# Two prompt blocks attend between the sample pieces of a hybrid decoder layer, with smaller page rings

## The chip, the cores and the metric

The kernel runs on one core of a Trainium2 chip. The metric is the device time of one execution in microseconds.

## The reference

One decoder layer for a prompt of 1024 tokens and for 8 samples with 8 tokens each, with the same weights (float32): a half FFN, a mixer (attention and a short convolution), another half FFN, a gated embedding and a norm. The change lies in the attention of the mixer, which picks at most 256 keys per token with an indexer and attends over these alone:

```
def indexer_select(iq, iw, ik, qpos, topk):
    logits = jnp.einsum('bthd,bld->bthl', iq, ik) * (IDX_DIM ** -0.5)
    score = jnp.einsum('bth,bthl->btl', w, jax.nn.relu(logits))
    score = jnp.where(adm[None], score, -jnp.inf)
    _, idx = lax.top_k(score, topk)
...
def gqa_attend(q, k_sel, v_sel, valid):
    s = jnp.einsum('btngd,btknd->btngk', qg, k_sel) * (HEAD_DIM ** -0.5)
    s = jnp.where(valid[:, :, None, None, :], s, -jnp.inf)
    p = jax.nn.softmax(s, axis=-1)
    o = jnp.einsum('btngk,btknd->btngd', p, v_sel)
```

The prompt attends in 8 blocks of 128 tokens over its own keys; block b sees 128 (b + 1) keys. In blocks 0 and 1 every admissible key is taken, since there are no more than 256; only blocks 2 to 7 need a search for the 256th score. A sample attends over 4096 keys and values in paged caches, and its own 8 new ones.

## The kernel before

The tokens are three chunks, two of 288 tokens (group a: the 64 sample tokens and prompt blocks 0 to 3) and one of 512 (group b: blocks 4 to 7). `Plan.order` writes one list of events for the whole program. Each engine walks this one list and does what it has for each event, in order, and waits on semaphores for the others. `weave` puts groups of events behind the products of a main sequence: group k of n comes behind product k * spots / n.

The main sequence here is `one_chunk(0)`, the first FFN of chunk 2: 22 gate and 22 up tiles with four product pieces of six matmuls each (`split_mm`, L1590 to L1592: high and low halves of a float32 product), and on every second up tile four quarters of a down-projection (`down`, 12 matmuls each; VectorE adds the result to `xb`, L1228), so 4 of 16 product pieces stand beside one. Into its product pieces from number 62 on are woven:

- 77 groups of `samples`. A step q is one of 36: four pairs of samples, each with eight key tiles and the new keys. `kq` (logits into PSUM bank 5, L1824 the mask, L1829 the keys) stands in group 2q; VectorE empties the bank with a running maximum (L1532). `ex` (ScalarE's exponential) stands in 2q + 1, `vt` (transposes into bank 6, L1838; ScalarE copies them to `PTs`, L1053) in 2q + 3, `vp` (values into bank 7, L1858; VectorE adds them to `sofar`, L1549) in 2q + 4. `vo` (a transposed sum into bank 6, copied by VectorE to `turned`) closes each pair.
- In every second of these groups one step of the bitwise search of the 256th score of blocks 2 and 3 (`bt`, L1295, VectorE).
- 49 groups of `prompt(BLOCKS[0])`: blocks 0 to 3 with eight units (heads) each. A unit has `qk` (logits into bank 5; VectorE adds the mask and takes the maximum, L1484, and ScalarE the exponential, L1028), one group later `ptr` (transposes into bank 6, L1789, copied by ScalarE to `PT_a`, L1040), and every second unit `pv` for a pair (values and, beside them, the inverse sums into bank 7, L1807 and L1810; VectorE copies and multiplies, L1523 and L1525). For the inverse sums ScalarE writes a diagonal matrix `dg` (L1037) from VectorE's reciprocal (L1514) before it copies the transposes.
- 1 empty group and 8 of `mixed`, 135 groups in all over 112 product pieces.

Blocks 4 to 7 do the same later, in the second FFN of chunks 0 and 1, with `PT_b` and the `prompt` groups.

The sample's key and value tiles (512 KB each, 32 of each kind) are loaded by SP from `kv_flat` into rings of three slots for keys (L749) and four for values (L756). SP gathers the pages into `kv_flat` before that (L740), and it also loads the weights (L662), all in the order of the list; a key load waits until the logits of the step that held its slot are done, a value load for the values of that step.

Of the kernel before, what the change touches and what calls it, by code (L numbers as in the profile page):

```python
# [11 lines left out]
NS = NB * DT  # L12
# [28 lines left out]
K_RING, V_RING = 3, 4  # L41
# [65 lines left out]
class Plan:  # L107
# [285 lines left out]
    def number(self):  # L393
# [7 lines left out]
        for e in self.events:  # L401
# [18 lines left out]
            elif kind == "d":  # L420
                for m in (2 * e[4], 2 * e[4] + 1):
                    add("down", *e[1:4], m)
            elif kind == "sq":
                add("sq", *e[1:])
                if e[3]:
                    add("ssq", *e[1:])
            elif kind == "scale":
                add("scale", *e[1:])
                if e[1] < 4:
                    add("xn_hi", *e[1:])  # L430
                    if e[3] in POOL_LO:
                        add("xn_pool", *e[1:])
                    if e[3] in DVE_LO:
                        add("xn_dve", *e[1:3], DVE_LO[e[3]])
            else:
                add(kind, *e[1:])
                if kind == "pv":
                    add("dg", *e[1:])
                    if e[2] % 2 == 1:
                        add("o", *e[1:])  # L440


def program(nc, t_in, t_out, x_spill, idx_flat, kv_flat):
# [5 lines left out]
    with ctx:  # L449
# [20 lines left out]
        dg = at("dg", [128, 2, 128], f32, 4704)  # L470
# [65 lines left out]
        hits = {2: at("hits2", [128, 384], bf16, XNA + 35712), 3: at("hits3", [128, 512], bf16, XNA + 35712),  # L536
# [3 lines left out]
        equal = [at("equal_a", [128, 512], bf16, XNA + 17152), at("equal_b", [128, 1024], bf16, FREE + 13312)]  # L540
        ties = [at("ties_a", [128, 512], fp16, XNA + 18176), at("ties_b", [128, 1024], fp16, XNB + 28928)]
# [11 lines left out]
        above = at("above", [128, HW], bf16, XNA + 8192)  # L553
        cum = at("cum", [128, HW], fp16, XNA + 12320)
        Sa = [at(f"Sa{s}", [128, 512], f32, FREE + 2048 * s) for s in range(2)]
        qs = at("qs", [128, 4, 128], f32, XNA + 29184)
        sofar = at("sofar", [128, 128], f32, XNA + 31232)
        s_nb, s_fade, s_l = [at(name, [128, LAST + 1], f32, XNA + 31744 + 256 * i) for i, name in enumerate(("s_nb", "s_fade", "s_l"))]
        joined, turned = [at(name, [128, 128], f32, XNA + 33280 + 512 * i) for i, name in enumerate(("joined", "turned"))]
        new_f = at("new_f", [128, NB, DT], f32, XNA + 35328)  # L560
        mask_new = at("mask_new", [128, NS], bf16, XNA + 35584)

        pages = at("pages", [128, 57, 128], f32, XNA)
        k_tile, v_tile = (lambda n: 33 + 8 * (n % K_RING)), (lambda n: 8 * (n % V_RING))
# [47 lines left out]
        qk_done, smax_done, max_step, nb_done, exp_done, ri_done, dg_done = sem("qk_done"), sem("smax_done"), sem("max_step"), sem("nb_done"), sem("exp_done"), sem("ri_done"), sem("dg_done")  # L612
# [37 lines left out]
        def _(sp):  # L650
# [100 lines left out]
            def value_load(k):  # L751
                if k == 2:
                    sp.wait_ge(smask_ready, 1)
# [88 lines left out]
        def _(act):  # L842
# [165 lines left out]
            def queries(b, half):  # L1008
                g = group(b)
                if b == 0:  # L1010
                    act.wait_ge(s_pv, total("vp"))
# [67 lines left out]
        def _(dve):  # L1079
# [296 lines left out]
            def number_ties(b):  # L1376
                i, t, e, ti = choice_of(b)
                if b == 2:
                    dve.wait_ge(s_o, 4)
# [128 lines left out]
            def inverse(b, r, i):  # L1508
# [4 lines left out]
                wait(dve, dg_done, u - 2)  # L1513
# [70 lines left out]
        def _(pe):  # L1584
# [179 lines left out]

            def logits(b, r, i):
                g, half, tile, h = group(b), r // 4, r // 2 % 2, r % 2
                o, k = qk_pieces(b)[i]
                if r % 4 == 0 and i == 0:
# [3 lines left out]
                    if b == 0:  # L1772
                        pe.wait_ge(s_evac, total("kq"))
                wait(pe, smax_done, n("qk", b, r, i) - 1)
# [3 lines left out]
            def transposes(b, r, i):  # L1778
                g, q = group(b), n("ptr", b, r, i)
                o, k = page_groups(b)[i]  # L1780
                if r == 0 and i == 0 and b in (0, 4):
                    if b == 0:
                        pe.wait_ge(s_o, 4)
                    else:
                        pe.wait_ge(xnf_done, n("scale", 2, 1, KT - 1))
                pe.wait_ge(exp_done, n("pv", b, r))
                wait(pe, pt_done, q - 1)
# [4 lines left out]
            def attend(b, r):  # L1792
# [5 lines left out]
                if r % 2 == 0:  # L1798
                    wait(pe, o_done, n("o", b, r + 1) - 1)
# [8 lines left out]
                for h in range(2):  # L1808
                    rows = q_rows(r - 1 + h)[0]
                    mm(ps[rows, 7, c0 + 128:c0 + 256], ones[:, 0:64], dg[:, h, :], start=True, stop=True).then_inc(pv_done, 1)  # L1810

            def sample_qk(q):
# [6 lines left out]
                wait(pe, s_evac, q)  # L1819
# [12 lines left out]
            def sample_transposes(q):  # L1832
                pe.wait_ge(s_exp, q + 1)
                wait(pe, s_pt, q)
                wait(pe, s_copied, turns[0])
# [7 lines left out]
            def sample_values(q):  # L1843
                p, c = divmod(q, STEPS)
                pe.wait_ge(s_pt, q + 1)
                wait(pe, s_ov, q)
# [15 lines left out]
            turns, before_turn, evicted = [0], {}, 0  # L1862
            for e in events:
                if e[0] == "vt":
                    evicted = n(*e)
                elif e[0] == "vo":
                    before_turn[e[1]] = evicted

            def sample_turn(p):
                pe.wait_ge(s_joined, p + 1)  # L1870
                pe.wait_ge(s_pt, before_turn[p])
                transpose(ps[:, 6, 0:128], joined[:, :], ident[:, 0, :]).then_inc(s_turned, 1)
                turns[0] = p + 1
# [87 lines left out]
```

## Time and profile before

| | us |
|---|---|
| median of 3 runs (2510.67 to 2518.96) | 2514.05 |
| the profiled execution | 2514.1 |
| its span, first to last instruction | 2512.3 |
| TensorE (PE) busy, share of the span | 2373.0, 94% |
| VectorE (DVE) busy | 1216.6, 48% |
| ScalarE (ACT) busy | 1100.5, 44% |
| GpSimd (POOL) busy | 913.7, 36% |

TensorE is busy nearly all the time; the page's chain of work that ended last lies on it for 74% of the span. What a change can win is TensorE's idle time and, where its clock was granted at the lower level, its slow time; both are read by stage.

### The profile page before, as it was taken

How to read it: one execution, taken by the hardware profiler on the slowest of the kernel's cores; microseconds unless marked ns; L12 is line 12 of the kernel's file. 1: busy time of each engine (PE TensorE's matmuls, PEld its weight loads, DVE VectorE, ACT ScalarE, POOL GpSimd, SP SyncE). 2: the span in 40 equal slices, each digit the busy share in tenths (PEclk: the TensorE clock that was granted, in tenths of full speed). 3: DMA queues.
4: the chain of work that ended last, by engine and by line, in shares of the span. 5: the costliest groups of instructions: out<-in, count | busy, mean ns of one | idle time of the engine just before them, and what ended most of it. 6: DMA issues, size and time to landing. Idle time of an engine off the chain costs nothing.

```text
span 2512.3 us, 39752 instructions
## 1 busy us (share of the span) xinstructions
PE 2373.0 (94%) x14790; PEld 2080.1 (83%) x14790; DVE 1216.6 (48%) x3033; ACT 1100.5 (44%) x1860; POOL 913.7 (36%) x449
## 2 busy tenths in 40 slices
PE   6999999989999999889999988899999999999998
PEld 6999999867886676667876988788999988888887
DVE  3232223534777776644556677674342423322344
ACT  4223222643553444456463546765652333322432
POOL 5334333413443222223443422223224545544441
PEclk9999999999999999889999999999999999999999
DMA  5333244564656765111421211112123222322222
GB/s 187 98 115 115 95 138 160 195 203 136 216 169 214 227 193 168 67 49 65 145 95 68 94 59 51 51 51 69 67 68 107 86 93 98 103 102 92 94 83 80
DMA packets 162243, 286.85 MB, mean 114 GB/s; under 512 B 16129, under 2 KB 102402, under 8 KB 157954
## 3 DMA queue, kind: packets, MB, share of 16 engines
q1 hardware_dynamic: 159360, 280.58, 33.8%
q10 hardware_dynamic: 2690, 3.72, 0.4%
q8 instruction: 118, 1.93, 0.3%
q14 instruction: 75, 0.61, 0.1%
HBM read 273.90 MB, written 52.29 MB: 130 GB/s over the span
## 4 chain that ended last, share of the span: by engine, by line
PE 74%; DVE 10%; ACT 6%; issue 4%; DMA 2%; POOL 2%; DVEq 1%; ACTq 0%; SPq 0%
PE ps L1590 22%; PE ps L1592 21%; PE ps L1591 21%; PE ps L1807 1%; PE ps L1858 1%; PE ps L1789 1%; PE ps L1829 1%; ACT w_hi L873 1%; DMA raw<-in_w_gu 1%; DVE ps L1127 1%; POOL d_lo L799 1%; PE ps L1725 1%; POOL w_lo L799 1%; ACT L918 1%; PE ps L1838 1%
## 5 line engine op out<-in xcount | busy, mean ns | idle before, releaser
L799 POOL TENSOR_TENSOR w_lo<-raw,w_hi 128x1024 fp32r<-128x1024 f32 x250 | 601.5, 2407 | 1039.2 <-ACT w_hi L873 1038.7
L1590 PE MATMUL ps<-xna_hi,w_hi 128*128 128x288 f32 x2000 | 602.7, 301 | 16.0 <-DVE xna_lo L1115 5.1
L1591 PE MATMUL ps<-xna_lo,w_hi 128*128 128x288 f32 x2000 | 594.4, 297 | 0.0
L1592 PE MATMUL ps<-xna_hi,w_lo 128*128 128x288 f32 x2000 | 594.3, 297 | 0.0
L1590 PEld LDWEIGHTS ps<-xna_hi,w_hi 128*128 128x128 f32 x2000 | 381.5, 191 | 29.2 <-issue 13.6
L1590 PE MATMUL ps<-xnb_hi,w_hi 128*128 128x512 f32 x1000 | 402.1, 402 | 0.0
L1592 PE MATMUL ps<-xnb_hi,w_lo 128*128 128x512 f32 x1000 | 392.9, 393 | 0.0
L1591 PE MATMUL ps<-xnb_lo,w_hi 128*128 128x512 f32 x1000 | 392.3, 392 | 0.0
L1591 PEld LDWEIGHTS ps<-xna_lo,w_hi 128*128 128x128 f32 x2000 | 381.3, 191 | 0.3
L1592 PEld LDWEIGHTS ps<-xna_hi,w_lo 128*128 128x128 f32 x2000 | 380.5, 190 | 0.0
L799 POOL TENSOR_TENSOR d_lo<-raw,d_hi 128x1024 fp32r<-128x1024 f32 x90 | 218.3, 2427 | 438.5 <-ACT d_hi L873 438.4
L873 ACT ACTIVATE w_hi<-raw 128x1024 fp32r<-128x1024 f32 x250 | 263.2, 1054 | 131.1 <-DMA raw<-in_w_gu 113.6
L1228 DVE SCALAR_TENSOR_TENSOR xa<-ps,xa 128x288 f32<-128x288 f32 x352 | 155.1, 454 | 184.5 <-PE ps L1592 183.6
L1590 PEld LDWEIGHTS ps<-xnb_hi,w_hi 128*128 128x128 f32 x1000 | 190.1, 190 | 51.0 <-issue 13.9
L1590 PE MATMUL ps<-ha_hi,d_hi 128*128 128x288 f32 x704 | 214.4, 305 | 18.1 <-DVE xa L1228 16.2
L1592 PEld LDWEIGHTS ps<-xnb_hi,w_lo 128*128 128x128 f32 x1000 | 189.4, 189 | 40.9
L1591 PEld LDWEIGHTS ps<-xnb_lo,w_hi 128*128 128x128 f32 x1000 | 189.9, 190 | 36.7
L1591 PE MATMUL ps<-ha_lo,d_hi 128*128 128x288 f32 x704 | 209.5, 298 | 0.0
L1592 PE MATMUL ps<-ha_hi,d_lo 128*128 128x288 f32 x704 | 209.5, 298 | 0.0
L1228 DVE SCALAR_TENSOR_TENSOR xb<-ps,xb 128x512 f32<-128x512 f32 x176 | 120.1, 690 | 171.7 <-PE ps L1592 170.5
L873 ACT ACTIVATE d_hi<-raw 128x1024 fp32r<-128x1024 f32 x90 | 94.8, 1054 | 175.8 <-PE ps L1592 167.5
L1590 PEld LDWEIGHTS ps<-ha_hi,d_hi 128*128 128x128 f32 x704 | 134.0, 190 | 22.8 <-DVE xa L1228 20.3
(313 smaller groups left out, 3482.8 us busy)
## 6 DMA issues: line engine op xcount, KB each, us to landing
raw<-in_w_gu SPq DMA_DIRECT2D x176, 512.0 KB, 3.5
raw<-in_w_d SPq DMA_DIRECT2D x88, 512.0 KB, 3.5
raw<-in_w_ring SPq DMA_DIRECT2D x74, 512.0 KB, 3.5
kv_flat<-in_vk_pages SPq DMA_DIRECT2D x256, 128.0 KB, 3.1
pages<-kv_flat SPq DMA_DIRECT2D x64, 512.0 KB, 5.4
idx_flat<-in_idx_pages SPq DMA_DIRECT2D x256, 32.0 KB, 2.3
idxp<-idx_flat SPq DMA_DIRECT2D x8, 1024.0 KB, 7.3
x_spill<-xa SPq DMA_DIRECT2D x4, 576.0 KB, 4.3
```

Source lines behind the costliest of these rows:

```text
L799: g_.tensor_tensor(lo[slot][:, :, :], raw[l % 2][:, :, :], hi[slot][:, :, :].bitcast(f32), ALU.subtract).then_inc(lo_done, 1)
L873: A(hi[slot][:, :, :], raw[l % 2][:, :, :], ACT.Copy).then_inc(hi_done, 1)
L918: A(silu[g][:, own(c)], z, ACT.Silu).then_inc(silu_done, 1)
L1127: v.tensor_tensor(z, silu[g][:, own(c)], z, ALU.mult).then_inc(hmul_done, 1)
L1228: v.scalar_tensor_tensor(out=x[g][:, m, own(c)], in0=ps[:, 3 + (i - 1) % 2, 0:CH[c][1]], scalar=0.5, in1=x[g][:, m, own(c)], op0=ALU.mult, ...
L1590: mm(out, shi, mhi, start=first, stop=False)
L1591: mm(out, shi, mlo, start=False, stop=False)
L1592: return mm(out, slo, mhi, start=False, stop=last)
L1725: mm(ps[:, 3 + q % 2, 0:k], iqT[g][p0:p0 + 64, h // 2, lcol(b):lcol(b) + 128], ikT[p0:p0 + 64, o:o + k], start=True, stop=True).then_inc(i ...
L1789: last = transpose(ps[:, 6, 128 * j:128 * j + 128], Sx[g][r % 2][:, 128 * (o + j):128 * (o + j) + 128], ident[:, 0, :])
L1807: mm(ps[rows, 7, c0:c0 + 128], V[:, j, rows], PT[g][h][:, j, :], start=j == 0, stop=j == b)
L1829: last = mm(ps[64 * b:64 * b + 64, 5, 0:k], qs[:, p, 64 * b:64 * b + 64], keys, start=False, stop=True, skip_group_check=True)
```

## The change

`samples` now carries blocks 0 and 1 as well, as 16 units i: `qk` in group 7 + 4i, `ptr` in group 10 + 4i, the `pv` of a pair in every second group 7 + 4i ahead of the `qk`. After the samples only blocks 2 and 3 follow, as 25 groups; so there are 77 + 25 + 1 + 8 = 111 groups over 112 product pieces. The last search steps of blocks 2 and 3 (`room`, `ties`, `pick`) stand in the samples' last groups. The prompt's buffers now lie beside the pages and not in their place; both rings have two slots. In SP's order a key load now stands behind the value load of the same group, two steps ahead of its use (before: three steps ahead, the values four). A bank of PSUM is handed over by the last reader's semaphore, whichever kind of piece came before. The diagonals are gone: the matmul takes the reciprocal itself, broadcast to 64 columns, as stationary operand and the identity as the moving one.

```diff
-K_RING, V_RING = 3, 4
+K_RING, V_RING = 2, 2
...
-        for k in range(3, 32):
-            put(2 * step_of(k - 3), 5, ("kl", k))
         for k in range(2, 32):
-            put(2 * max(step_of(k) - 2, 0), 6, ("vl", k))
-        groups = [[("kl", 0)], [("vl", 0)], [("kl", 1)], [("vl", 1), ("kl", 2)]]
+            put(2 * step_of(k - K_RING), 6, ("kl", k))
+            put(2 * step_of(k - V_RING) + 4, 5, ("vl", k))
+        for i, e in enumerate((("qb", 0, 0), ("ql", 0, 0), ("qb", 0, 1), ("ql", 0, 1))):
+            put(1 + i, 6, e)
+        units = [(b, r) for b in range(2) for r in range(8)]
+        for i in range(18):
+            first = 7 + 4 * i
+            if i > 2 and i % 2:
+                put(first, -2, ("pv", *units[i - 3]))
+                put(first, -1, ("pv", *units[i - 2]))
+            if i < 16:
+                put(first, 0, ("qk", *units[i], 0))
+            if 0 < i < 17:
+                put(first + 3, 3.5, ("ptr", *units[i - 1], 0))
+            if i in (4, 8):
+                put(first + 1, 6, ("qb", 1, i // 8))
+                put(first + 2, 6, ("ql", 1, i // 8))
+        groups = [[("kl", 0)], [("vl", 0)], [("kl", 1)], [("vl", 1)]]
...
-        units = self.prompt(BLOCKS[0])
-        units[3].append(("room", "A"))
-        for i, e in enumerate((("ties", 2), ("pick", 2), ("ties", 3), ("pick", 3))):
-            units[5 + 3 * i].append(e)
+        for i, e in enumerate((("room", "A"), ("ties", 2), ("pick", 2), ("ties", 3), ("pick", 3))):
+            groups[66 + 2 * i].append(e)
+        units = self.prompt(BLOCKS[0][2:])
...
-                if i == 0:
-                    u = n("pv", b, r)
-                    act.wait_ge(ri_done, u)
-                    wait(act, pv_done, u - 2)
-                    A(dg[:, r % 2, :], ident[:, 0, :], ACT.Copy, scale=ri[:, r % 2:r % 2 + 1]).then_inc(dg_done, 1)
...
+            def bank_for(bank, read, value):
+
+                if bank in last_reader:
+                    pe.wait_ge(*last_reader[bank])
+                last_reader[bank] = (read, value)
...
-                pe.wait_ge(dg_done, n("dg", b, r))
+                pe.wait_ge(ri_done, n("pv", b, r))
...
-                    mm(ps[rows, 7, c0 + 128:c0 + 256], ones[:, 0:64], dg[:, h, :], start=True, stop=True).then_inc(pv_done, 1)
+                    mm(ps[rows, 7, c0 + 128:c0 + 256], ri[:, h:h + 1].to_broadcast([128, 64]), ident[:, 0, :], start=True, stop=True).then_inc(pv_done, 1)
```

On TensorE, a step in the middle of the samples before: values of one step (`PTs`), a product piece, transposes (`Sa`), then the next logits, here without the product's later matmuls.

```order
L1858 MATMUL ps<-pages,PTs_121 64x128 [waits v_loaded2,s_ov,s_pt]
L1858 MATMUL ps<-pages,PTs_121 64x128 x7
L1590 MATMUL ps<-xnb_hi,w_hi_66 128x512 [waits lo_done,silu_done]
...
L1838 MATMUL ps<-ident,Sa_183 128x128 [waits s_pt,s_exp]
L1838 MATMUL ps<-ident,Sa_183 128x128 x3
L1824 MATMUL ps<-smask,sel_51 64x512 [waits s_evac]
```

The same place in the changed kernel (its L1861 is L1858 of before, L1793 L1789, L1811 L1807, L1782 L1775, L1828 L1824); `small` holds the reciprocals.

```order
L1861 MATMUL ps<-pages,PTs_121 64x128 [waits v_loaded1,s_ov,s_pt]
L1861 MATMUL ps<-pages,PTs_121 64x128 x7
L1793 MATMUL ps<-ident,Sx_a_162 128x128 [waits s_pt,exp_done]
...
L1811 MATMUL ps<-PT_a_165,V 64x128 [waits pt_done,ri_done,s_ov,si_evac]
L1811 MATMUL ps<-PT_a_166,V 64x128
L1814 MATMUL ps<-ident,small 64x128 x2
L1782 MATMUL ps<-kT_115,qb_hi_169 128x128 [waits s_evac]
L1783 MATMUL ps<-kT_115,qb_lo_173 128x128
L1843 MATMUL ps<-ident,Sa_181 64x128 [waits pt_done,s_exp]
...
L1828 MATMUL ps<-smask,sel_51 64x512 [waits smax_done]
```

Between sample pieces now stand a unit's transposes, the values of a pair and the logits of the next unit, and the sample logits wait for the prompt's maximum (`smax_done`) where they waited for their own (`s_evac`).

On SP, in the middle of the samples, before:

```order
L749 DMA pages<-kv_flat 128x8x128 [waits s_mm]
L756 DMA pages<-kv_flat 128x8x128 [waits s_pv]
L662 DMA raw_65<-in_w_gu 128x1024 [waits lo_done]
L749 DMA pages<-kv_flat 128x8x128 [waits s_mm]
L756 DMA pages<-kv_flat 128x8x128 [waits s_pv]
L749 DMA pages<-kv_flat 128x8x128 [waits s_mm]
```

and now:

```order
L764 DMA pages<-kv_flat 128x8x128 [waits s_pv]
L759 DMA pages<-kv_flat 128x8x128 [waits s_mm]
L672 DMA raw_63<-in_w_gu 128x1024 [waits lo_done]
L764 DMA pages<-kv_flat 128x8x128 [waits s_pv]
L759 DMA pages<-kv_flat 128x8x128 [waits s_mm,kv_gathered2]
```

The value load (L764, which waits for a step's values) has come ahead of the key load (L759), and the weight loads stay behind both.

## Rows read from the trace of the kernel before

**Rows 1.** Windows: us, busy time by engine (instructions), clock, DMA share, GB/s
```profile
786.00:1018.00 232.00, 228.38 (x1465) 162.05 (x1466) 159.54 (x508) 106.38 (x204) 59.51 (x25) 0.99 0.69 204
1018.00:1100.00 82.00, 65.12 (x292) 50.51 (x291) 42.32 (x124) 40.86 (x98) 16.98 (x7) 0.79 0.15 52
1100.00:1182.00 82.00, 75.28 (x464) 59.64 (x463) 35.11 (x109) 45.96 (x93) 17.49 (x8) 1.00 0.13 46
```
**Rows 2.** Waits of PE, 1018 to 1100: us in total, times, longest
```profile
PE ps L1775 <- DVE small L1484: 6.0, 5, 2.1
PE ps L1789 <- ACT PT_a L1040: 4.6, 2, 3.8
```
**Rows 3.** Timeline of PE, 1018 to 1100: start, duration, instruction
```profile
1026.40 0.63 PE L1591 MATMUL ps<-xnb_lo,w_hi 128*128 128x512 f32 x1
1026.83 0.63 PE L1592 MATMUL ps<-xnb_hi,w_lo 128*128 128x512 f32 x1
...
1037.57 0.39 PE L1590 MATMUL ps<-xnb_hi,w_hi 128*128 128x512 f32 x1
1037.80 0.39 PE L1591 MATMUL ps<-xnb_lo,w_hi 128*128 128x512 f32 x1
...
1093.60 0.63 PE L1592 MATMUL ps<-xnb_hi,w_lo 128*128 128x512 f32 x1
```
**Rows 4.** Timeline of PE, one sample step from 911 us on
```profile
911.08 0.41 PE L1824 MATMUL ps<-smask,sel 128*64 128x512 bf16 x2
...
912.18 1.04 PE L1858 MATMUL ps<-pages,PTs 128*64 128x128 f32 x16
...
913.15 0.50 PE L1590 MATMUL ps<-xnb_hi,w_hi 128*128 128x512 f32 x1
...
916.57 0.41 PE L1824 MATMUL ps<-smask,sel 128*64 128x512 bf16 x2
```
**Rows 5.** Timeline of VectorE and ScalarE in the same step
```profile
914.78 0.69 DVE L1532 TENSOR_SCALAR_CACHE_REDUCE Sa<-ps 128x512 f32<-128x512 f32 x1 [0.17 <-issue]
...
915.28 0.60 ACT L1053 ACTIVATE PTs<-ps 128x512 f32<-128x512 f32 x1 [2.61 <-PE ps L1838]
...
916.03 0.60 DVE L1295 TENSOR_SCALAR_CACHE_REDUCE hits<-score,small_i 128x384 bf16<-128x384 f32 x1
...
918.37 0.69 DVE L1532 TENSOR_SCALAR_CACHE_REDUCE Sa<-ps 128x512 f32<-128x512 f32 x1 [0.17 <-issue]
```
**Rows 6.** Groups by form, 1018 to 1182: busy us, mean ns, idle before
```profile
L1028 ACT ACTIVATE Sx_a<-Sx_a,small 128x256 f32<-128x256 f32 x8 | 4.0, 505 | 12.9 <-DVE small L1493 12.9
L1484 DVE CUSTOM_DVE_ANT_0 Sx_a<-ps,score 128x256 f32<-128x256 f32 x8 | 3.4, 424 | 9.5 <-PE ps L1776 8.9 <-issue 0.5
L1523 DVE COPY inv_a<-ps 128x128 f32<-128x128 f32 x16 | 4.7, 292 | 9.7 <-PE ps L1810 9.5
L1525 DVE TENSOR_TENSOR attn_a<-ps,inv_a 128x128 f32<-128x128 f32 x16 | 4.7, 292 | 0.5
```
**Rows 7.** Waits of PE, 786 to 1018: us in total, times, longest
```profile
PE ps L1838 <- DVE turned L1563: 2.0, 2, 1.4
```
**Rows 8.** The tile `pages`: ns min/median/max of an issue; last line: landing
```profile
L749 SPq DMA_DIRECT2D pages<-kv_flat x32: 359/360/1713, 670.2 to 973.9; - x32
L756 SPq DMA_DIRECT2D pages<-kv_flat x32: 359/472/1919, 674.9 to 980.3; - x32
...
DMA to landing us min/median/max: 3.9/5.4/7.7
```
**Rows 9.** Lines L1037, L1810, L1697: ns min/median/max, first and last start
```profile
L1037 ACT ACTIVATE dg<-ident,small x64: 384/401/403, 1027.3 to 1861.5; 128x128 f32<-128x128 f32 x64
...
L1810 PE MATMUL ps<-dg,ones x128: 272/273/421, 1031.1 to 1868.5; 128*64 128x128 f32 x128
...
L1697 PE MATMUL ps<-ident,rstd x100: 270/275/582, 16.2 to 2504.8; 128*128 128x128 f32 x100
```
**Rows 10.** Waits of PE, 1490 to 1880 (blocks 4 to 7)
```profile
PE ps L1789 <- ACT PT_b L1040: 10.2, 10, 2.0
...
PE ps L1807 <- issue: 5.7, 7, 1.5
```

More of the change, by code:

```diff
@@ L436, in number @@
                 add(kind, *e[1:])
[L437 to L440, printed above, removed]
+                if kind == "pv" and e[2] % 2 == 1:
+                    add("o", *e[1:])
 def program(nc, t_in, t_out, x_spill, idx_flat, kv_flat):
@@ L539, in program @@
         late_hits = {4: at("hits4_late", [128, 640], bf16, XNB + 25088), 5: at("hits5_late", [128, 768], bf16, XNB + 26368)}
-        equal = [at("equal_a", [128, 512], bf16, XNA + 17152), at("equal_b", [128, 1024], bf16, FREE + 13312)]
-        ties = [at("ties_a", [128, 512], fp16, XNA + 18176), at("ties_b", [128, 1024], fp16, XNB + 28928)]
+        equal = [at("equal_a", [128, 512], bf16, FREE + 6400), at("equal_b", [128, 1024], bf16, FREE + 13312)]
+        ties = [at("ties_a", [128, 512], fp16, FREE + 7424), at("ties_b", [128, 1024], fp16, XNB + 28928)]
         Sx = [[at(f"Sx_a{s}", [128, 512], f32, XNA + 2048 * s) for s in range(2)], [at(f"Sx_b{s}", [128, 1024], f32, XNB + 4096 * s) for s in range(2)]]
@@ L550, in program @@
         inv = [at("inv_a", [128, 128], f32, XNA + 16384), at("inv_b", [128, 128], f32, XNB + 24576)]
-        above = at("above", [128, HW], bf16, XNA + 8192)
-        cum = at("cum", [128, HW], fp16, XNA + 12320)
+        above = at("above", [128, HW], bf16, XNA)
+        cum = at("cum", [128, HW], fp16, XNA + 4128)
         Sa = [at(f"Sa{s}", [128, 512], f32, FREE + 2048 * s) for s in range(2)]
[L556 to L564, printed above, removed]
+        qs = at("qs", [128, 4, 128], f32, XNA + 16896)
+        sofar = at("sofar", [128, 128], f32, XNA + 18944)
+        s_nb, s_fade, s_l = [at(name, [128, LAST + 1], f32, FREE + 4096 + 256 * i) for i, name in enumerate(("s_nb", "s_fade", "s_l"))]
+        joined, turned = [at(name, [128, 128], f32, FREE + 4864 + 512 * i) for i, name in enumerate(("joined", "turned"))]
+        new_f = at("new_f", [128, NB, DT], f32, FREE + 5888)
+        mask_new = at("mask_new", [128, NS], bf16, FREE + 6144)
+        pages = at("pages", [128, 8 * (V_RING + K_RING), 128], f32, XNA + 19456)
+        k_tile, v_tile = (lambda n: 8 * (V_RING + n % K_RING)), (lambda n: 8 * (n % V_RING))
         slot_of = lambda tile: pages[:, tile:tile + 8, :].rearrange("p (b r) n -> p b (r n)", b=2)
@@ L1010, in queries @@
                 if b == 0:
-                    act.wait_ge(s_pv, total("vp"))
+                    act.wait_ge(smask_ready, 1)
                 act.wait_ge(prod_done, last_in[g] + 1)
@@ L1512, in inverse @@
                 dve.wait_ge(exp_done, u)
-                wait(dve, dg_done, u - 2)
+                wait(dve, pv_done, u - 2)
                 v.reciprocal(ri[:, s:s + 1], rs[:, s:s + 1]).then_inc(ri_done, 1)
@@ L1763, in values @@
                 last.then_inc(v_t, 1)
+            last_reader = {}
+            def bank_for(bank, read, value):
+                if bank in last_reader:
+                    pe.wait_ge(*last_reader[bank])
+                last_reader[bank] = (read, value)
             def logits(b, r, i):
@@ L1771, in logits @@
                     pe.wait_ge(v_copied, g + 2)
-                    if b == 0:
-                        pe.wait_ge(s_evac, total("kq"))
-                wait(pe, smax_done, n("qk", b, r, i) - 1)
+                bank_for(5, smax_done, n("qk", b, r, i))
                 mm(ps[:, 5, 0:k], qb_hi[g][half][:, h, tile, :], kT[h][:, o:o + k], start=True, stop=False)
@@ L1780, in transposes @@
                 o, k = page_groups(b)[i]
[L1781 to L1785, printed above, removed]
+                if r == 0 and i == 0 and b == 4:
+                    pe.wait_ge(xnf_done, n("scale", 2, 1, KT - 1))
                 pe.wait_ge(exp_done, n("pv", b, r))
-                wait(pe, pt_done, q - 1)
+                bank_for(6, pt_done, q)
                 for j in range(k):
@@ L1798, in attend @@
                 if r % 2 == 0:
-                    wait(pe, o_done, n("o", b, r + 1) - 1)
+                    bank_for(7, o_done, n("o", b, r + 1))
                     return
                 pe.wait_ge(pt_done, n("ptr", b, r, len(page_groups(b)) - 1))
-                pe.wait_ge(dg_done, n("dg", b, r))
+                pe.wait_ge(ri_done, n("pv", b, r))
                 c0 = 256 * (tile % 2)
@@ L1818, in sample_qk @@
                     pe.wait_ge(v_copied, 2)
-                wait(pe, s_evac, q)
+                bank_for(5, s_evac, q + 1)
                 half, k, key = (c // 4, 512, 8 * p + c) if c < 8 else (1, NS, None)
@@ L1833, in sample_transposes @@
                 pe.wait_ge(s_exp, q + 1)
-                wait(pe, s_pt, q)
-                wait(pe, s_copied, turns[0])
+                bank_for(6, s_pt, q + 1)
                 if q % STEPS < 8:
@@ L1845, in sample_values @@
                 pe.wait_ge(s_pt, q + 1)
-                wait(pe, s_ov, q)
+                bank_for(7, s_ov, q + 1)
                 if q == 0:
@@ L1860, in sample_values @@
                 last.then_inc(s_pv, 1)
[L1862 to L1867, printed above, removed]
             def sample_turn(p):
                 pe.wait_ge(s_joined, p + 1)
-                pe.wait_ge(s_pt, before_turn[p])
+                bank_for(6, s_copied, p + 1)
                 transpose(ps[:, 6, 0:128], joined[:, :], ident[:, 0, :]).then_inc(s_turned, 1)
-                turns[0] = p + 1
             does = {"begin": begin, "p": product, "d": down, "sums": sums, "spread": spread, "iw": head_weights, "wm": head_matrix,
```

9 lines of the change are left out of this document (2 added, 7 removed).

## The prediction

> **What bounds the kernel now.** I read the windows by stage first, then who TensorE waited for in the stage with the most idle time, then single matmuls in the timeline. Times are of the profiled execution: span 2512.3 us, 2514.1 us with the 1.8 us around it, which is also the median of the runs (2514.05), so the sum below is made against 2514.1.
>
> The change lives in the second half of the first FFN of chunk 2, where TensorE is the engine with work in hand all the time, so only its idle time and its clock can be won. The windows [rows 1] split it in three. While the sample pieces run (786 to 1018 us) TensorE is busy 228.4 of 232 us: 3.6 us idle. While prompt blocks 0 and 1 attend (1018 to 1100) it is busy 65.1 of 82 us, 16.9 us idle, and the granted clock is 0.79. While blocks 2 and 3 attend (1100 to 1182) it idles 6.7 us at clock 1.00. The bad stretch is thus the one with the small blocks: their matmuls are too short to cover the chain from logits over VectorE and ScalarE back to TensorE. The waits of that stretch say the same: TensorE waited for the masked maximum (L1484), which empties bank 5, and for the PT copy (L1040) [rows 2]. Half of the stretch's clock loss shows in single matmuls: the same 512-column product starts every 0.23 us at the level of 2.4 GHz and every 0.43 us at 1.2 GHz [rows 3]; around each fall of the clock TensorE did short matmuls with waits of up to 2.1 and 3.8 us between them [rows 2].
>
> **Moving blocks 0 and 1: what it removes.** The stretch 1018 to 1100 as such goes. Its 16 units (8 per block) have to be done elsewhere, but its stalls are not carried along by themselves: 16.9 us of idle time, and the slow clock. For the clock the lower bound is the 34 products of 512 columns that ran at the slow level (the last at 1093.60, [rows 3]), 34 x 0.20 = 7 us; the upper bound is all that is missing, 0.21 x 82 = 17 us, of which about 8 lie in idle time already counted. I take 10, as it is nearest to the lower bound plus the short matmuls of the same stretches. Together 27 us (24 to 34).
>
> **What the new place costs.** The weave now spreads 111 groups over 112 products where it spread 135, so each sample group gets a product of its own (before, some two groups shared one). In the trace a sample step (logits, values, product, transposes, product) takes 5.5 us from logits to logits [rows 4]. A prompt unit now comes every two steps: its logits stand one group after sample logits and one before the next, all in bank 5; likewise its transposes in bank 6 and its values in bank 7. So each bank must be emptied within one group, where sample pieces had two.
>
> Worked through for a unit without a down-projection beside it. TensorE: sample logits 1.1 us, values 1.0, one product 1.4 (912.18 less 911.08, 913.15 less 912.18, and six matmuls of 0.23) [rows 3, 4]; the unit's logits and, in every second unit, the values of a pair, 0.2 and 0.6; sample transposes 0.4; another product 1.4. The next sample logits would start 5.6 us (6.2 with the pair) after the first. VectorE in that time: maximum of the sample logits and its scalar, done some 1.0 us after them; the running sum after the values; then one step of the block 2 and 3 search, which holds it from 916.03 to 918.2, 2.2 us [rows 5]; then, with the pair, the copy and product of 0.29 us each, then L1484, 0.42 [rows 6]. That ends about 5.8 us (6.4) after the start: 0.2 to 0.3 us late. ScalarE then does the unit's exponential, 0.5 us, ahead of the sample's PT copy, 0.6 us [rows 5, 6], and the sample's values wait again some 0.3 us. So 0.6 us per unit, more where VectorE lags: in the trace it began emptying the sample logits 2.6 us after they were done (914.78 against 912.18) and nobody noticed. 4 of 16 units have down-projections beside them, which leave 2.7 us more per group: they stall nothing. 12 x 0.6 = 7 us. Twice a sample's transposed sum (L1868 of the new kernel) stands directly before a unit's transposes in bank 6, with no product between; the same copy of `turned` cost up to 1.4 us with one between [rows 7], so 1.5 us each, 3 us.
>
> **The rings.** Keys of step q+2 may be loaded only when step q's logits are through. SP comes to the value load first, which waits for the values (2.1 us after the logits began), issues it in 0.47 us, then the key load in 0.36: 2.9 us. A load lands 5.4 us after issue in the median, 7.7 at most [rows 8]. That is 8.3 us, 10.6 at worst, against two steps of 5.5 us and the 0.2 us until keys are read: 11.2 us. Normally hidden with 2.9 us to spare; early on, page gathers share the queue and a few loads will come late: 3 us (0 to 37, see the rivals). Weight loads queued behind these waits on SP were behind the same kind of wait before. Sum of the new place: 7 + 3 + 3 = 13 us, from 0 (all covered, as the samples' 3.6 us of today suggest) to 27 (each unit loses what it lost in its old place).
>
> The rule that speaks against this part is in the Trainium skill, Perfetto Trace Analysis, section Optimizing Tensor Performance (Matmuls): independent matmul groups should rotate through different PSUM banks, so that emptying one overlaps the next. [...]
>
> **Blocks 2 and 3** keep their units, now with one product per group instead of 0.83. Of 6.7 us idle I take 2 off (from 3 worse, for the pipeline's fresh start at block 2, to 5 better).
>
> **No diagonals.** 64 ScalarE instructions of 0.40 us go [rows 9], 32 of them in blocks 4 to 7, together with their wait for VectorE's reciprocal, which stood ahead of the PT copy on ScalarE. TensorE's matmuls stay as many: with the reciprocal as the broadcast stationary operand and the identity moving, as in L1697, which takes 275 ns against 273 [rows 9]: nothing. In blocks 4 to 7 TensorE waited 10 times for the PT copy, 10.2 us, and 5.7 us in 7 gaps before the values [rows 10]; 17 x 0.4 would be 7 us, but some of those gaps end in something else a moment later. I take 4 (0 to 8).
>
> **Sum:** 27 - 13 + 2 + 4 = 20 us, 2514.1 - 20 = 2494 us.
>
> **Rivals.**
> 1. The shared banks take back the whole gain: each moved unit loses 1.7 us (27 / 16) as before. For it: VectorE was already 2.6 us behind [rows 4, 5]; one round of its sample work takes 3.6 us (914.78 to 918.37) of the step's 5.5, and a unit adds 1 to 1.5 us to every second round, gated by TensorE's results, so it may never catch up between down-projections. Against: TensorE's products of 1.4 us stand between all turns. 2514.1 - 2 - 4 = 2508 us, within what can be told from no change (0.3%, 7.5 us). Chance 0.17.
> 2. Slower: the two-slot rings become the bound. The loop logits, values, value load, key load, landing, logits takes 2.9 us plus the landing for two steps, and there are 15 such pairs. From a landing of 11.2 - 2.9 = 8.3 us on, each further microsecond costs 15 us; it outweighs the gain of 20 from 9.7 us on. With twice today's median, 10.8 us, it costs 37 us: 2494 + 37 = 2531 us. For it: the maximum of 7.7 us is near, and DMA was 69% busy in the stage [rows 1, 8]. Against: the same bytes now have 13 products and 16 units more time, and fewer loads are in flight. Chance 0.10.
> 3. Nearly everything is covered: only the rings' 3 us are lost, blocks 2 and 3 give 3 and the diagonals 7: 27 - 3 + 3 + 7 = 34, 2480 us. Chance 0.14.
>
> **How the numbers follow.** The forecast has 0.59. Faster by over 0.3%: the forecast, rival 3 and a sliver of rival 1, 0.74; within 0.3%: most of rival 1 and the forecast's worst end, 0.15; slower: rival 2, 0.11. The range goes from 2479, just under rival 3, to 2513: this leaves out rival 2 and the best half of rival 3's surroundings, under 2 in 10.
>
> **What would show it.** In the new profile: the stretch with blocks 0 and 1 gone and the stage after the samples at clock 1.00; TensorE idle 12 to 20 us while the samples run, its waits naming L1484's and L1532's successors (bank 5), the PT copies and `turned`, hardly the pages; no `dg` instructions, and the PT_b waits near 6 us instead of 10.2. A clock under 0.95 in the sample stage, or waits for pages of over 10 us, would prove the sum wrong; so would blocks 4 to 7 unchanged for the 4 us.

## The result and the profile after

| | before | after |
|---|---|---|
| median, us | 2514.93 (4 runs, 2510.67 to 2518.96) | 2475.09 (4 runs, 2472.73 to 2477.16) |
| the profiled execution; its span | 2514.1; 2512.3 | 2474.76; 2473.0 |
| ratio of the times | | 0.9847 [0.983, 0.9863] |

The changed kernel is 1.5% faster: 39 us in the profiled execution where 20 were forecast. 2475 lies 4 us below the range. The sign and the place of the gain were right; what the new place would cost, and what the clock would give back, were not.

Where the time went is read best from two whole stages, each cut at the same instructions in both kernels: stage A from the first sample logits to the first transposes of blocks 4 to 7, stage B from there to the last of these transposes. The columns are those of [rows 1]. Before:

```profile
786.00:1512.70 726.70, 682.37 (x4032) 543.49 (x4033) 448.55 (x1228) 364.00 (x689) 233.92 (x109) 0.97 0.38 119
1512.70:1863.20 350.50, 318.93 (x2513) 302.29 (x2514) 194.22 (x604) 221.67 (x364) 88.82 (x37) 0.98 0.16 56
```

After:

```profile
783.80:1475.10 691.30, 667.83 (x4032) 532.94 (x4032) 428.35 (x1228) 349.76 (x655) 233.86 (x109) 0.99 0.41 125
1475.10:1822.70 347.60, 315.64 (x2513) 299.40 (x2514) 194.00 (x604) 212.59 (x332) 88.78 (x37) 0.99 0.17 57
```

Stage A is 35.4 us shorter, stage B 2.9. What lies before A is 2.2 us shorter, what follows B 1.2 longer (650.3 against 649.1): together the 39.3 us of the spans. (The 2.2 say little: stage A starts anywhere between 783.0 and 788.4 us in the runs below.) TensorE runs the same 4032 matmuls in stage A, so its columns split the 35.4. Idle time (stage less busy) fell from 44.3 to 23.5 us, by 20.9. Busy time fell from 682.4 to 667.8, by 14.5, and nearly all of that is the clock. In the stretch of blocks 0 and 1 TensorE's clock was at the lower of its two levels in four spells before:

```profile
1024.90:1035.10 10.20, 8.68 (x29) 6.67 (x30) 4.68 (x19) 5.22 (x17) 1.30 (x1) 0.50 0.15 53
1055.60:1062.40 6.80, 6.03 (x21) 4.67 (x22) 4.18 (x15) 4.61 (x13) 0.08 (x2) 0.50 0.23 80
1069.30:1079.50 10.20, 6.45 (x29) 5.04 (x29) 2.29 (x12) 6.19 (x14) 2.35 (x1) 0.50 0.14 51
1089.70:1096.50 6.80, 5.96 (x28) 4.55 (x27) 1.98 (x11) 2.69 (x10) 2.14 (x1) 0.50 0.24 80
```

These are 34.0 us, and TensorE was busy in 27.1 of them. Four more spells elsewhere in stage A make it 40.4 busy us at the lower level; after the change there are 12.7 in all. At half the clock, half of such time is lost (estimate): 20.2 us before and 6.4 after, which is 13.8 of the 14.5. The windows that answer to [rows 1] agree:

```profile
784.00:1049.00 265.00, 260.27 (x1676) 187.36 (x1673) 175.22 (x612) 127.92 (x266) 64.98 (x28) 1.00 0.63 187
1049.00:1130.00 81.00, 76.71 (x473) 60.28 (x472) 39.80 (x119) 51.47 (x93) 26.81 (x12) 1.00 0.22 72
```

The stretch of 82 us at clock 0.79 has no counterpart. The sample stage carries 16 units more and idles 4.7 us (265.00 less 260.27) where it idled 3.6. Blocks 2 and 3 idle 4.3 us, where they idled 6.7. Who TensorE waits for in both windows (answering to [rows 2, 7]):

```profile
PE ps L1793 <- ACT PT_a L1043: 2.9, 3, 2.0
PE ps L1828 <- issue: 2.5, 1, 2.5
PE ps L1828 <- DVE small L1485: 1.5, 1, 1.5
PE ps L1861 <- ACT PTs L1056: 1.4, 3, 0.8
PE ps L1793 <- ACT Sx_a L1036: 1.0, 1, 1.0
PE ps L1793 <- DVE turned L1564: 1.0, 2, 0.5
PE ps L1833 <- DMA pages<-kv_flat: 0.8, 1, 0.8
```

All the waits that sharing of the banks and the smaller rings could add in the sample stage are here: one wait of sample logits for a unit's maximum (1.5 us), three for `PTs`, two for `turned`, one for a page. They make 4.7 us; the 2.5 us ahead of the first sample logits are in neither window and stand in both kernels.

Why the banks cost so little is seen in the timeline, in the two kinds of sample step that the prediction worked through. TensorE: start, duration, instruction.

```profile
879.27 0.41 PE L1828 MATMUL ps<-smask,sel 128*64 128x512 bf16 x2
...
882.99 0.44 PE L1811 MATMUL ps<-PT_a,V 128*64 128x128 f32 x4
...
885.80 0.41 PE L1828 MATMUL ps<-smask,sel 128*64 128x512 bf16 x2
...
891.29 0.41 PE L1828 MATMUL ps<-smask,sel 128*64 128x512 bf16 x2
...
897.03 0.41 PE L1828 MATMUL ps<-smask,sel 128*64 128x512 bf16 x2
```

VectorE in the same steps: the maximum of the step with a pair, then the start of the search and the maximum of the step without one.

```profile
884.75 0.28 DVE L1485 CUSTOM_DVE_ANT_0 Sx_a<-ps,score 128x128 f32<-128x128 f32 x1
...
893.92 0.59 DVE L1298 TENSOR_SCALAR_CACHE_REDUCE hits<-score,small_i 128x384 bf16<-128x384 f32 x1
...
896.27 0.29 DVE L1485 CUSTOM_DVE_ANT_0 Sx_a<-ps,score 128x128 f32<-128x128 f32 x1 [0.18 <-issue]
```

Without a pair, the unit's maximum L1485 ends at 896.56, 5.27 us after the logits at 891.29; the next logits come after 5.74 us and do not wait. With a pair it ends at 885.03, 5.76 us after the start, and the next logits come after 6.53. So bank 5 is empty 0.5 to 0.8 us early. Of all 16 units nine are 0.4 to 0.9 us early, six, with a down-projection or more products ahead of the next sample logits, 3.7 to 8.6, and one is late.

That late unit tests the margin. One VectorE operation ahead of it, L1546, 0.21 us in the median, took 2.29 us:

```profile
823.35 2.29 DVE L1546 SCALAR_TENSOR_TENSOR s_l<-s_l,s_fade 128x1 f32<-128x1 f32 x1
...
828.09 0.29 DVE L1485 CUSTOM_DVE_ANT_0 Sx_a<-ps,score 128x128 f32<-128x128 f32 x1
```

It began while an operation of GpSimd ran, and ended 0.02 us after that one:

```profile
823.23 2.39 POOL L807 TENSOR_TENSOR d_lo<-raw,d_hi 128x1024 fp32r<-128x1024 f32 x1 [1.56 <-ACT d_hi L881]
```

TensorE's row:

```profile
828.44 0.41 PE L1828 MATMUL ps<-smask,sel 128*64 128x512 bf16 x2 [1.53 <-DVE small L1485]
```

VectorE was 2.08 us late and TensorE waited 1.53: the first 0.55 us cost nothing. This is the sample stage's only wait for L1485.

In blocks 4 to 7 (answering to [rows 10]) the transposes wait less for the copy of `PT_b`, but other matmuls wait for it more:

```profile
PE ps L1793 <- ACT PT_b L1043: 8.1, 8, 1.8
...
PE ps L1811 <- issue: 6.7, 7, 1.5
PE ps L1811 <- ACT PT_b L1043: 2.1, 1, 2.1
PE ps L1782 <- ACT PT_b L1043: 1.7, 1, 1.7
```

All waits for `PT_b` together make 11.9 us, where they made 11.2 (10.2 and, at the values, 1.0). The stage rows say the same: in stage B TensorE idles 32.0 us, before 31.6. What fell there is busy time, 318.9 to 315.6 us for the same 2513 matmuls, at clock 0.99 instead of 0.98.

### The profile page after: what moved, and what is told of

The parts are those of the page before. It is cut to its first block, busy times and chain, and to the rows that moved or that the text cites. A ratio compares the mean times of both kernels' runs of the same rounds, so it can differ in the third digit from the quotient of the medians.

```text
span 2473.0 us, 39625 instructions
## 1 busy us (share of the span) xinstructions
PE 2353.7 (95%) x14790; PEld 2064.6 (83%) x14790; DVE 1196.4 (48%) x3033; ACT 1077.6 (44%) x1794; POOL 913.4 (37%) x449
## 4 chain that ended last, share of the span: by engine, by line
PE 76%; DVE 10%; ACT 5%; issue 3%; DMA 2%; DVEq 2%; POOL 1%; ACTq 0%; SPq 0%
PE ps L1591 23%; PE ps L1593 22%; PE ps L1592 22%; PE ps L1811 1%; PE ps L1793 1%; PE ps L1833 1%; PE ps L1861 1%; DMA raw<-in_w_gu 1%; ACT w_hi L881 1%; DMA idxp<-idx_flat 1%; DVE hits L1298 1%; POOL d_lo L807 1%; PE ps L1726 1%; PE ps L1739 1%; ACT L926 1%
```

## The experiments

The question is why the gain was twice the forecast. One theory: the product that now stands between any two pieces covers nearly every handover, and the old stretch cost more than was put down for it. The rivals: the missing diagonals are worth far more than 4 us; the new place does cost what was forecast, and something else pays for it. The table has the stage A of each run; "over the changed kernel" is the difference of the medians to 2475.09. The kernel before ran beside each at 2512.47 to 2517.01, and by the ratios to it these differences come out 2 to 3 us otherwise, so none is known better than that.

| run | median, us | ratio to before | stage A | TensorE idle in A | busy in A |
|---|---|---|---|---|---|
| before | 2514.93 | | 726.7 | 44.3 | 682.4 |
| no diagonals, alone | 2499.38 | 0.9943 [0.9927, 0.9959] | 714.2 | 42.5 | 671.7 |
| spacing, alone | 2502.58 | 0.9956 [0.994, 0.9972] | 711.5 | 39.8 | 671.7 |
| both, no move | 2492.49 | 0.9909 [0.9892, 0.9925] | 705.6 | 34.5 | 671.1 |
| only block 0 moved | 2492.57 | 0.9909 [0.9894, 0.9925] | 709.9 | 38.1 | 671.8 |
| after | 2475.09 | 0.9847 [0.983, 0.9863] | 691.3 | 23.5 | 667.8 |
| after, diagonals back | 2478.68 | 0.987 [0.9851, 0.9889] | 692.8 | 25.8 | 667.0 |
| after, dense groups | 2513.71 | 0.9989 [0.9976, 1.0002] | 729.1 | 50.3 | 678.8 |
| rings, alone | 2516.55 | 1.001 [0.9999, 1.0022] | 726.5 | 46.0 | 680.5 |
| after, search + 0.33 us | 2482.44 | 0.9868 [0.9847, 0.989] | 695.2 | 27.1 | 668.1 |
| after, search + 0.85 us | 2489.09 | 0.9896 [0.9881, 0.9911] | 702.3 | 32.6 | 669.7 |
| after, search + 1.7 us | 2509.41 | 0.9973 [0.9959, 0.9987] | 726.4 | 48.1 | 678.3 |

**The diagonals alone, in the kernel before.**

```diff
-                    A(dg[:, r % 2, :], ident[:, 0, :], ACT.Copy, scale=ri[:, r % 2:r % 2 + 1]).then_inc(dg_done, 1)
-                    mm(ps[rows, 7, c0 + 128:c0 + 256], ones[:, 0:64], dg[:, h, :], start=True, stop=True).then_inc(pv_done, 1)
+                    mm(ps[rows, 7, c0 + 128:c0 + 256], ri[:, h:h + 1].to_broadcast([128, 64]), ident[:, 0, :], start=True, stop=True).then_inc(pv_done, 1)
```

> The kernel before with the diagonals removed and nothing else. Theory 1 (the old place of blocks 0 and 1 cost some 34 us, 17 idle and 17 slow clock; the diagonals are a side gain): 2 to 6 us faster than before, most of it in blocks 4 to 7; the stretch of blocks 0 and 1 keeps over 12 us of idle time and a clock under 0.85. Theory 2 (the 0.40 us on ScalarE ahead of each PT copy was what made the short blocks stall): 10 us faster or more, and that stretch idles under 10 us.

13 to 14 us faster by the medians and the ratio; 17.9 between the two profiled executions, where stage B gives 4.0 (346.5 us; 2.8 of it busy time) and stage A 12.5, and not through waits:

```profile
783.00:1497.20 714.20, 671.74 (x4032) 535.69 (x4033) 447.79 (x1228) 353.85 (x657) 234.22 (x109) 0.99 0.38 121
...
1013.00:1090.00 77.00, 59.73 (x304) 46.78 (x303) 43.23 (x127) 38.85 (x86) 17.64 (x9) 0.91 0.16 55
```

The stretch of blocks 0 and 1 still idles 17.3 us (16.9 in [rows 1]), but the granted clock is 0.91 instead of 0.79: 10.6 of stage A's 12.5 us are busy time. Neither theory holds whole: the gain is larger than theory 1 allowed, and the stalls that theory 2 blamed are still there. The edit takes an operation off ScalarE and changes both operands of the matmul; which of the two lets the clock stay up, no run separates.

**The same edit undone in the changed kernel** (each diagonal in a place of its own, the matmuls on `ones` again).

```diff
+                    A(dg[g][r % 2], ident[:, 0, :], ACT.Copy, scale=ri[:, r % 2:r % 2 + 1]).then_inc(dg_done, 1)
```

> The changed kernel with the diagonals put back. Theory 1: 3 to 5 us slower than the changed kernel (2478 to 2480 us), nearly all in blocks 4 to 7. Theory 2 (in the new place every handover of a bank is so tight that 0.40 us more on ScalarE per unit costs as much again): 8 us slower or more, with waits for PTs and PT_a while the samples run.

Only 3.6 us over the changed kernel by the medians, 5.8 by the ratios. In the profiled execution stage A is 1.5 us longer and stage B 2.9. The rows of A and B:

```profile
783.00:1475.80 692.80, 667.04 (x4033) 531.55 (x4033) 428.23 (x1228) 359.05 (x687) 233.35 (x109) 0.99 0.40 125
1475.80:1826.30 350.50, 319.15 (x2514) 302.24 (x2515) 194.21 (x604) 221.65 (x364) 88.85 (x37) 0.98 0.16 56
```

Busy time in A does not rise, so the clock does not fall there. The wait for the copy is again that of [rows 10]:

```profile
PE ps L1800 <- ACT PT_b L1050: 10.2, 10, 2.1
```

But stage B idles 31.4 us with the diagonals and 32.0 without them: the waits only move from one matmul to another, and the 2.9 us are busy time (319.2 against 315.6), at clock 0.98 instead of 0.99. So the forecast's 4 us came about, but not for its reason, shorter waits. Such a difference can come without diagonals, too: the last run below has none, and its stage B took 349.1 us at clock 0.98. The diagonals are thus worth 13 to 14 us in the kernel before and 2 to 6 in the changed one. They do not explain the surplus: with the diagonals left in, the change still brings 33 us.

**The rings alone, in the kernel before.**

```diff
-K_RING, V_RING = 3, 4
+K_RING, V_RING = 2, 2
...
+            put(2 * step_of(k - K_RING), 6, ("kl", k))
+            put(2 * step_of(k - V_RING) + 4, 5, ("vl", k))
```

> The kernel before with both page rings at two slots and the loads placed as in the changed kernel. Theory 1: hidden, 0 to 2 us slower, TensorE waits for pages under 2 us in all. The forecast's term: 3 us slower. The forecast's second rival (the rings become the bound): 10 us slower or more, at every second step a wait for pages.

2516.55 us, ratio 1.001 [0.9999, 1.0022], with a single wait of 0.3 us for a page:

```profile
PE ps L1828 <- DMA pages<-kv_flat: 0.3, 1, 0.3
```

The smaller rings cost nothing that the waits show, although the steps are shorter in this kernel; the time alone, between nothing and 5.5 us longer by its interval, could not tell 0 from the forecast's 3. The rival of the rings as the bound is out.

**One product per group for blocks 0 to 3, in their old place** (the sample groups squeezed into the products ahead of them).

```diff
-        first = weave(first, groups + units + [[]] + mixed(0), 62, -2)
+        cut = len(spots) - 2 - len(units) - 9
+        first = weave(first, units + [[]] + mixed(0), cut, -2)
+        first = weave(first, groups, 62, cut)
```

> The kernel before, but each group of blocks 0 to 3 gets a product of its own, and the 77 sample groups share 53 products before them. Theory 1 (the short blocks stall because there is too little TensorE work between one unit's steps): idle time in the stretch of blocks 0 and 1 falls to some 10 us with one product each, the clock rises to about 0.9, and the samples idle a few us more: 8 to 15 us faster than before. Rival (blocks 0 and 1 stall only because nothing but products stands between their steps, so that only the samples' pieces help): within 4 us of before.

10 to 12 us faster:

```profile
785.60:1497.10 711.50, 671.66 (x4032) 537.37 (x4032) 437.81 (x1228) 361.34 (x687) 233.89 (x109) 0.98 0.39 121
...
785.00:987.00 202.00, 198.65 (x1344) 138.95 (x1345) 143.84 (x497) 95.25 (x188) 47.66 (x20) 1.00 0.77 225
987.00:1070.00 83.00, 70.90 (x356) 57.03 (x354) 43.41 (x130) 46.51 (x103) 24.27 (x10) 0.94 0.18 61
```

As theory 1 said: the samples do not mind the squeeze (3.4 us idle in 202), the small blocks idle 12.1 us in 83 and gain clock, 0.94. Over stage A busy time falls by 10.7 us, nearly what the diagonals took, and idle time by 4.5.

**Both at once, still without the move.** The edit is the sum of the two diffs.

> The kernel before with two edits that need no move of blocks 0 and 1: one product per group for blocks 0 to 3 (the sample groups squeezed into the products ahead of them), and no diagonals. By themselves they gave 11 and 14 us. Theory 1 (the old place loses by its dense groups and by the falls of the clock that come with them, so both edits take from the same 34 us; the move gives what sample pieces between the units add to that): the two overlap, 15 to 22 us off the kernel before, so 2493 to 2500 us, and 17 to 24 us above the changed kernel. Rival (the place itself is worth little, and spacing plus missing diagonals are the whole gain): 30 us or more off, under 2485 us.

```profile
788.40:1494.00 705.60, 671.11 (x4033) 536.93 (x4033) 437.70 (x1228) 351.54 (x655) 234.37 (x109) 0.99 0.39 122
...
990.00:1070.00 80.00, 70.39 (x355) 56.45 (x355) 43.24 (x130) 41.99 (x89) 24.55 (x10) 0.96 0.18 62
```

22 to 25 us off, 16 to 17 over the changed kernel. By the medians the two are nearly additive, so the expected overlap did not show there. In the stage it did: 21.1 us against 12.5 + 15.2. The clock is won once (busy time 671.1, as with either alone), the idle time falls by 9.8. So 22 to 25 of the 39 us were to be had with blocks 0 and 1 where they stood; the move, with the rings and the wider spacing that come with it, brings the rest, 14.3 us of it in stage A, 11.0 of these as idle time.

**Only block 0 moved.**

```diff
-        units = [(b, r) for b in range(2) for r in range(8)]
+        units = [(0, r) for r in range(8)]
...
-        units = self.prompt(BLOCKS[0][2:])
+        units = self.prompt(BLOCKS[0][1:])
```

> The changed kernel with only block 0's units between the samples' pieces; block 1 attends behind them with blocks 2 and 3 (37 groups there; 0.91 products per group in all). Theory 1 (each short block costs its share of the old stretch): about half of the old loss is left, 12 to 20 us slower than the changed kernel, with the clock under 1.00 where block 1 attends. Rival (the loss comes from the start after the samples, with any block): under 6 us slower.

17.5 us over the changed kernel, so a bit over half of the gain is there. The clock hardly falls, against the expectation: where block 1 attends (1033 to 1150) it is 0.99, with 12.0 us of idle time in 117. Its groups lie closer again (block 1's units come back as groups of their own), and the handover costs more per unit than with both blocks moved:

```profile
PE ps L1825 <- DVE small L1482: 4.6, 4, 1.7
```

**The changed kernel with dense groups** (24 empty groups behind the units, so samples and units get 0.83 products per group, as before the change).

```diff
-        first = weave(first, groups + units + [[]] + mixed(0), 62, -2)
+        first = weave(first, groups + units + [[] for _ in range(25)] + mixed(0), 62, -2)
```

> The changed kernel with 24 empty groups added behind the units, so that its groups lie 0.83 products apart, as before the change. Theory 1 (one product between two groups is what covers the handover of a bank; the margin is some 0.8 us): groups that share a product stall 1 us each, 6 to 14 us slower than the changed kernel, idle time in the samples' stage over 10 us, and waits for L1485 (maximum) and PTs. Rival (the samples' pieces themselves cover the handover): within 3 us of the changed kernel.

The whole gain is gone, 38.6 us by the medians, far more than was expected.

```profile
786.70:1515.80 729.10, 678.83 (x4032) 538.62 (x4032) 439.58 (x1228) 346.29 (x651) 234.58 (x109) 0.98 0.38 119
...
786.00:1051.00 265.00, 243.03 (x1585) 169.91 (x1586) 177.90 (x610) 124.84 (x267) 59.88 (x25) 0.99 0.61 181
1051.00:1130.00 79.00, 67.52 (x383) 52.79 (x381) 35.91 (x109) 40.75 (x77) 17.18 (x8) 0.91 0.14 48
```

```profile
PE ps L1828 <- DVE small L1485: 9.5, 8, 3.3
PE ps L1793 <- ACT PT_a L1043: 4.1, 2, 3.4
PE ps L1782 <- DVE small L1485: 4.0, 3, 2.0
```

Stage A is 2.4 us longer than in the kernel before. The sample window idles 22.0 us (4.7 in the changed kernel), and the largest wait in it is that of the first rival: 9.5 us for bank 5, emptied by the prompt's maximum. That is not all of the 38.6: the rest of the 22.0 is spread over `PTs` (3.3), the reciprocal (L1515, 3.2) and smaller ones, the window of blocks 2 and 3 idles 11.5 us (4.3), and busy time in stage A is 11.0 us longer. Not separated either are the operations of VectorE that end with one of GpSimd, as above: L1546 is 0.95 to 2.02 us long in six places there, in two in the changed kernel. Compared with the kernel that only lacks the diagonals (ratio 0.9943, groups just as dense, blocks not moved), the move itself then costs 12 to 14 us.

**More work for VectorE in the changed kernel.** One more operation in each of the 32 search steps (once, or twice), which lengthens VectorE's chain to the unit's maximum and leaves TensorE's work alone; in a third run the operation has 32 columns.

```diff
+                for again in range(1):
+                    v.tensor_scalar(hits[3][:, :], sc(3), cand[:, 1:2].bitcast(f32), None, ALU.is_ge, ALU.add, accum_out=reached[:, 1:2])
+                    dve.drain()
```

> The changed kernel with one operation of VectorE done twice in each of the 32 search steps of blocks 2 and 3 (0.75 us and its drain, some 0.9 us more). The forecast had VectorE 0.2 to 0.3 us late at each of 12 units: then 12 x 0.9, 10 us slower or more. Theory 1 (it is some 0.5 to 0.8 us early there): under 4 us slower.

> As the run before, with the operation done three times in each search step (some 1.8 us more). Theory 1: now 1.0 to 1.3 us past the margin at 12 units, 10 to 18 us slower. The forecast's chain: 12 x 1.8 and more, over 20 us slower. If VectorE is not what the units wait for: under 5 us.

> The changed kernel with one more VectorE operation in each of the 32 search steps, over 32 columns and not 512: about 0.3 us instead of 0.85 us (estimate from the one-column operations of 0.21 us beside it and the flush behind it). It works the margin out: between the start of one sample step's logits and the next the changed kernel's trace shows the bank empty 0.5 to 0.7 us early. Theory 1 (that margin is what covers the handover): 0.3 us a step stays inside it, under 4 us above the changed kernel. The forecast's chain (the bank 0.2 to 0.3 us late already): each 0.3 us counts in 12 units, 4 us, and again in the sample's next values, 7 us or more in all.

| added to a search step | over the changed kernel | waits of sample logits for the unit's maximum: us, times |
|---|---|---|
| nothing | | 1.5, 1 |
| 0.33 us | 7.4 | 2.5, 2 |
| 0.85 us | 14.0 | 3.7, 9 |
| 1.7 us | 34.3 | 12.3, 10 |

The last column comes from these rows, of the 0.33, the 0.85 and the 1.7 us:

```profile
PE ps L1864 <- ACT PTs L1056: 2.7, 5, 1.0
PE ps L1831 <- DVE small L1488: 2.5, 2, 1.9
```

```profile
PE ps L1864 <- ACT PTs L1056: 5.5, 7, 1.5
PE ps L1831 <- DVE small L1488: 3.7, 9, 1.2
```

```profile
PE ps L1831 <- DVE small L1488: 12.3, 10, 1.7
PE ps L1864 <- ACT PTs L1056: 9.0, 7, 2.4
```

With 0.33 us one unit more than before waits. With 0.85 us nine do, one of them 1.2 us and the others 0.3 on average (2.5 / 8), and `PTs` is late behind them. At 1.7 us ten wait 1.2 each (12.3 / 10), which is 1.7 less a margin of 0.5. So the margin is there, and no larger than the timeline shows.

In time the three runs cost what the forecast's chain had said for them or more (7, 10 and over 20 us), and more than theory 1 allowed (under 4, under 4, 10 to 18). The chain's premise, a bank that is late already at 12 units, is not in the trace: the changed kernel has one such wait. What theory 1 left out is what hangs on a late unit: at 0.85 us idle time in stage A grows by 9.2 us, 2.2 of it waits for the maximum, 4.1 for `PTs` and 3.3 for a sum of the down-projection (`xb`), by the names that the waits have; at 1.7 us busy time grows by 10.5 as well. For 0.33 us the medians do not decide: of the 7.4 us the profiled execution has 3.9 in stage A and the rest outside the stage that was lengthened, 2.0 of it ahead of it.

## Why the prediction was right and wrong

Right was where the gain would lie (the stretch at clock 0.79 is gone, the sample stage runs at 1.00), that the pages would not bind (one wait of 0.8 us), that the matmuls on the reciprocal cost nothing (0.273 us each in the median, as before), and the size of two small terms: blocks 2 and 3 gave 2.4 us for the 2 put down (6.7 less 4.3), the diagonals 2.9 in stage B for 4. The second was luck: the 4 were to come from shorter waits, and the waits of stage B did not shrink (idle 31.6 us, then 32.0); the clock gave them. Wrong were the two large terms, both to the same side.

- **"7 + 3 + 3 = 13 us" for the new place.** It measured 1.1 (4.7 less 3.6). The step that failed is "That ends about 5.8 us (6.4) after the start: 0.2 to 0.3 us late." TensorE's side of it was short by 0.1 and 0.3 (5.74 and 6.53 us for 5.6 and 6.2), VectorE's long by 0.5 and 0.6 (5.27 and 5.76). The working let the search start some 3.2 us after the logits (5.8 less 2.2 and 0.42); it starts after 2.63 (893.92 less 891.29). And block 0's maximum, 128 columns, takes 0.29, not the 0.42 of 256 columns from [rows 6]. A difference of two sums of 6 us was needed to 0.3 us; errors of 0.6 on one side turned its sign, and then each of 12 units was charged for it, while in the trace one of 16 waits and six have 3.7 us or more to spare. The `turned` handovers were put at 1.5 us each from the longest of [rows 7] and cost 0.5; the rings' 3 us were one wait of 0.8.
- **"I take 10" for the clock.** The busy time of the same 4032 matmuls in stage A fell by 14.5 us. The bounds of 7 and 17 held it; the choice of a value near the lower one did not. The step that failed is "of which about 8 lie in idle time already counted": in the four spells at the lower level TensorE idled 6.9 of 34.0 us, so half of 6.9, 3.4 us, was counted twice, and the busy 27.1 lost 13.6. The 34 long products are half of that (34 x 0.20 = 6.8); the short matmuls beside them lost as much.
- **The range.** Its lower end, 2479, went by the third rival, which paid the small new place against the middle of the old one (27); both at their ends, 34 less 1 with the 2 and 4 beside them, make 39 and 2475. The bounds of two unknown terms that were worked out in the text did not reach the range together.
- **What the account still lacks.** 31.4 us of the old place (16.9 idle and 14.5 busy) less 1.1, with 2.4 and 2.9, make 35.6. Of the 3.7 left, 2.7 are idle time in stage A behind blocks 2 and 3 (44.3 less 27.2 before, 23.5 less 9.0 after) and 2.2 less 1.2 lie outside both stages. The waits name most of the 2.7: behind blocks 2 and 3 TensorE waited 2.2 us for a sum of the down-projection (`xb`) and 0.9 for a `w_lo` of GpSimd, and now 0.4 and nothing. Why these came sooner is open.
- **The first rival** (the shared banks take all back) did not happen, but its mechanism is real: with groups 0.83 products apart all of the 39 us went, and the wait for the shared bank 5 was the largest in the sample stage (9.5 us of 22.0 idle). The Trainium skill, Perfetto Trace Analysis, section Optimizing Tensor Performance (Matmuls), asks independent matmul groups to rotate through PSUM banks, so that emptying one overlaps the next. The runs agree under a condition: with a product between two users of a bank the sample window idled 1.1 us more than before the sharing (4.7 for 3.6), with 0.83 products 22.0 us.
- **Credit.** The forecast gave the gain to the move. The runs without it show that 22 to 25 us come from more room for the small blocks and from the missing diagonals; the move adds some 15, and only since it comes with that room.

## What to carry to other kernels

A chain that is to be covered by products should be worked out for the exact shapes of the unit in question, and where the two sides differ by less than the error of either, the term is a coin toss between nothing and its full price: put both into the range. Cut both traces at the same instructions and split each stage into idle and busy time: with an equal number of matmuls the change in busy time is mostly what the clock gave or took, and the spells at the lower level show how much: 13.8 of the 14.5 us here, but, by the same estimate, only 1.8 of the 4.0 us by which busy time grew with just block 0 moved. A wait that shrinks under one name can grow under another, so judge it by the stage's idle time. Before work is moved between other pieces, try first what more products around it bring in its old place.

## What the runs showed of the hardware

- The granted clock does not follow the amount of idle time alone. Without the diagonals the stretch of blocks 0 and 1 idled as long (17.3 us, 16.9 before) at 0.91 instead of 0.79, and two unlike edits each gave back almost the same busy time (10.6 and 10.7 us), which did not add up when both were made (11.3). Which of the gaps pulls the clock down was not tried. In blocks 4 to 7 it is the same: with the diagonals gone idle time stayed (31.6 and 32.0 us) and busy time fell by 3.3.
- A VectorE operation on 128x1 elements (L1546) has a median of 0.21 us and took 2.29 and 1.44 in two of its 32 places; in the kernel before (L1545) it was 0.92 to 2.28 us long in seven. Each of these nine began while an operation of GpSimd of 2.4 us ran and ended within 0.02 us of its end. So a small operation of VectorE can be held until GpSimd's is over; which operations are held was not tried.
